# Orders at the seams of a four-layer decoder trunk, and unread columns of its first pooling tile

## The diff under test

Six things are changed. The first tile of each pooling layer leaves out its first columns: 16 in the z projection, the gated products and the output projection of layer 0; 16 in the u projection and 32 in the others in layer 1. VectorE's modulation pieces are placed one, two and one after the first three groups of a pooling tile (before: two and two after the second and the third). At the seam the squares and the statistics of item 1 come earlier, the keys and values of item 1 are projected there and not within item 0, and VectorE makes the odd half of its shifted activations. In the last layer the squares and the statistics of the final norm are moved by a step. In the last item two output projections of the item before it come ahead of the loop, and VectorE adds its squares one step earlier. At the very end ScalarE scales the second to last item after both norms of the last one.

```diff
+def skipped(l, t):
+    return ((0, 16), (16, 32))[l] if t == 0 else (0, 0)
...
-FILL = {0: (("rb", LAST - 1, 0), ("rb", LAST - 1, 1)), 1: (("rb", LAST - 1, 2), ("rb", LAST - 1, 3)),
-        2: (("rb", LAST - 1, 4),), 3: (("rb", LAST - 1, 5),), 4: (("rb", LAST - 1, 6),), 5: (("rb", LAST - 1, 7),),
-        6: (("rb", LAST, 0, 0), ("rb", LAST, 0, 1)), 7: (("st", "F", LAST - 1), ("rb", LAST, 0, 2), ("rb", LAST, 0, 3))}
+PRE = (("rb", LAST - 1, 0), ("rb", LAST - 1, 1))
+FILL = {0: (("rb", LAST - 1, 2), ("rb", LAST - 1, 3)), 1: (("rb", LAST - 1, 4),), 2: (("rb", LAST - 1, 5),),
+        3: (("rb", LAST - 1, 6),), 4: (("rb", LAST - 1, 7),), 5: (), 6: (("rb", LAST, 0, 0), ("rb", LAST, 0, 1)),
+        7: (("st", "F", LAST - 1), ("rb", LAST, 0, 2), ("rb", LAST, 0, 3))}
-Z_BANK = (0, 6, 2, 3, 0, 1, 6, 7)
+Z_BANK = (0, 6, 2, 3, 1, 0, 6, 7)
...
 def sq_at(i):
     if i < 0:
-        return {7: range(8)}
+        return {5: (0, 1, 2), 6: (3, 4, 5), 7: (6, 7)}
     if i + 1 < 8:
         return {2: (0, 1), 3: (2,), 4: (3, 4, 5), 5: (6,), 7: (7,)}
-    return {2: (0,), 3: (1,), 4: (2,), 5: (3,), 6: (4, 5), 7: (6, 7)}
+    return {3: (0, 1), 4: (2,), 5: (3, 4), 6: (5,), 7: (6, 7)}
...
# TensorE, pooling tiles
-                            i_ = pe.matmul(pb[:, b, :T], lhsT=w[:, k * 512 + j * 128:k * 512 + (j + 1) * 128],
-                                           rhs=h[:, k, :T], start=(k == 0), stop=(k == 7))
+                            i_ = pe.matmul(pb[:, b, ulo:T], lhsT=w[:, k * 512 + j * 128:k * 512 + (j + 1) * 128],
+                                           rhs=h[:, k, ulo:T], start=(k == 0), stop=(k == 7))
...
-                                           rhs=h[:, k, :T], start=(k == 0), stop=(k == 7))
+                                           rhs=h[:, k, zlo:T], start=(k == 0), stop=(k == 7))
...
-                                       rhs=m[:, kk, :T], start=(n == 0), stop=(n == 15))
+                                       rhs=m[:, kk, zlo:T], start=(n == 0), stop=(n == 15))
...
# TensorE, attention items
                         if u == 0:
-                            pe.wait_ge(s_h, H[(("B", i + 1), "h", 7)])
+                            pe.wait_ge(s_h, H[(("B", i + 1), "h", 6 if i == 0 else 7)])
+                            if i == 0:
+                                pe.wait_ge(s_hd, 4)
...
-                    if u == 1 and i - 1 >= 8:
+                    if u == 2 and i - 1 >= 8:
                         norm_sum(("st", "F", i - 1), ("F", i - 1))
-                    if 0 <= i + 1 < 8:
+                    if 0 <= i + 1 < 8 and i:
                         if u == K_AT:
                             k_group(i + 1, TB)
...
-                    if c == (0 if attn else 3) and i + 2 < NI:
+                    if c == 0 and i + 2 < NI:
                         norm_sum(("st", i + 2), ("B", i + 2))
...
+                if i < 0:
+                    k_group(1, TB)
+                    v_group(1, TB)
...
+            for key in PRE:
+                out_b(key[1], key[2])
             for u in range(8):
...
# ScalarE
+                    if u == 0 and i - 1 >= 8:
+                        for c in range(6, 8):
+                            act.wait_ge(s_rb, RB[(i - 1, c)])
+                            squares_b(("F", i - 1), c, xq[(i - 1) % 2])
-                    if u == 1 and i - 1 >= 8:
+                    if u == 2 and i - 1 >= 8:
...
-                for c in range(8):
+                for c in range(0, 8, 2 if i < 0 else 1):
                     if i + 2 < NI:
                         shifted(("B", i + 2), "h", c, h, layer_of(i + 2), TB)
...
                 if 8 <= i < LAST - 1:
-                    for c in range(4, 8):
+                    for c in range(4, 6):
                         act.wait_ge(s_rb, RB[(i, c)])
                         squares_b(("F", i), c, xq[i % 2])
...
-                    if hf == 1:
-                        x = xq[(LAST - 1) % 2][:, c, :]
-                        act.wait_ge(s_yp, c + 1)
-                        act.activation(out=x, in_=x, func=AF.Copy,
-                                       scale=vecs_sb[:, V_FG + c:V_FG + c + 1]).then_inc(s_yg, 1)
...
+            for c in range(8):
+                x = xq[(LAST - 1) % 2][:, c, :]
+                act.wait_ge(s_yp, c + 1)
+                act.activation(out=x, in_=x, func=AF.Copy, scale=vecs_sb[:, V_FG + c:V_FG + c + 1]).then_inc(s_yg, 1)
...
# VectorE
-                    if gi in (1, 2) and (l, t, 0) in VJOBS:
-                        ad_job(VJOBS[(l, t, 0)], 2 * gi - 2)
-                        ad_job(VJOBS[(l, t, 0)], 2 * gi - 1)
+                    if (l, t, 0) in VJOBS:
+                        for k in ((0,), (1, 2), (3,), ())[gi]:
+                            ad_job(VJOBS[(l, t, 0)], k)
...
-                    if u == 0 and i - 1 >= 8:
+                    if u == 1 and i - 1 >= 8:
                         add_squares(("F", i - 1), 1, xsq2, TB)
...
+                if i < 0:
+                    dve.wait_ge(s_mm, MM[("zb", 0, 7)])
+                    dve.wait_ge(s_tmp, TMP[(("B", 1), 7)])
+                    dve.wait_ge(s_ad, AD[("ad", 2, 5)])
+                    for c in range(1, 8, 2):
+                        dve.tensor_scalar(out=h[:, c, :], in0=xn[:, c, :], scalar1=gs[:, 16 + c:17 + c],
+                                          scalar2=mods[:, shift_col(2) + c:shift_col(2) + c + 1],
+                                          op0=ALU.mult, op1=ALU.add).then_inc(s_hd, 1)
+                    kv_out(1, TB)
+                    v_out(1, TB)
...
+            for key in PRE:
+                residual_b(key[1], key[2])
             for u in range(8):
...
+                if u == 6:
+                    add_squares(("F", LAST - 1), 0, xsq, TB)
+                    add_squares(("F", LAST - 1), 1, xsq2, TB)
```

More of the change, by code:

```diff
@@ L240, in build_nc @@
                 group(("t", i, 7), (7,))
+        if i < 0:
+            group(("k", 1), "p")
+            group(("v", 1), "p")
         for c in range(8):
@@ L246, in build_nc @@
                 group(("rb", i, c), (O_BANK[c],))
+    for key in PRE:
+        group(key, "p")
     for u in range(8):
@@ L291, in made @@
             return [("kv", c) for c in range(8)]
+        if f == ("B", 1):
+            return [("kv", c) for c in range(8)] + [("h", c) for c in range(0, 8, 2)]
         if f[0] == "B" and f[1] < 8:
@@ L389, in build_nc @@
         s_h = sem("s_h")
+        s_hd = sem("s_hd")
         s_u = sem("s_u")
@@ L594, in _ @@
                 nx = next_stage(l, t)
+                ulo, zlo = skipped(l, t)
                 for gi, g in enumerate(GORD):
@@ L617, in _ @@
                         for k in range(8):
-                            i_ = pe.matmul(pb[:, b, :T],
+                            i_ = pe.matmul(pb[:, b, zlo:T],
                                            lhsT=w[:, 4096 + k * 512 + j * 128:4096 + k * 512 + (j + 1) * 128],
-                                           rhs=h[:, k, :T], start=(k == 0), stop=(k == 7))
+                                           rhs=h[:, k, zlo:T], start=(k == 0), stop=(k == 7))
                         i_.then_inc(s_mm, 1)
@@ L644, in out @@
                         w = W[4 + kk // 8]
-                        i_ = pe.matmul(pb[:, b, :T], lhsT=w[:, (kk % 8) * 1024 + c * 128:(kk % 8) * 1024 + (c + 1) * 128],
-                                       rhs=m[:, kk, :T], start=(n == 0), stop=(n == 15))
+                        i_ = pe.matmul(pb[:, b, zlo:T], lhsT=w[:, (kk % 8) * 1024 + c * 128:(kk % 8) * 1024 + (c + 1) * 128],
+                                       rhs=m[:, kk, zlo:T], start=(n == 0), stop=(n == 15))
                         if n == 15:
@@ L888, in _ @@
                         if t == 0:
-                            act.activation(out=v[:, sl + j, 16:16 + HALO], in_=src[:, 0:HALO], func=AF.Identity,
+                            act.activation(out=v[:, sl + j, 16 + ulo:16 + HALO], in_=src[:, ulo:HALO], func=AF.Identity,
                                            scale=vsc[:, l * 16 + kk:l * 16 + kk + 1])
@@ L915, in _ @@
                         act.wait_ge(s_mm, MM[("z", l, t, g, j)])
-                        act.activation(out=sz[:, sl + j, :T], in_=pb[:, BANK[("z", l, t, g, j)], :T],
+                        act.activation(out=sz[:, sl + j, zlo:T], in_=pb[:, BANK[("z", l, t, g, j)], zlo:T],
                                        func=AF.Silu).then_inc(s_z, 1)
@@ L1034, in _ @@
                     expo(LAST, u + 1, 1)
[L1035 to L1039, removed]
+                for key in (FILL[u - 1] if u else PRE):
+                    if key[:2] == ("rb", LAST - 1):
+                        act.wait_ge(s_rb, RB[key[1:]])
+                        squares_b(("F", LAST - 1), key[2], xq[(LAST - 1) % 2])
             act.wait_ge(s_yf, YF[(LAST - 2, 7)])
@@ L1149, in _ @@
                     if t == 0:
-                        dve.memset(v[:, sl:sl + 4, 0:16], 0.0).then_inc(s_hal, 1)
```

(22 more changed lines are left out.)

## What the kernel has to compute

```python
for l in range(DEPTH):                               # DEPTH = 4, N_A = 2
    shift, scale, gate = jnp.split(c_act @ ada_w[l] + ada_b[l], 3, axis=-1)
    if l < N_A:
        h = modulate(rmsnorm(x, norm_g[l]), shift, scale)
        u, z = jnp.split(h @ a_w_in[l], 2, axis=-1)
        p = causal_multiscale_pool(u)                # trailing means over 2, 4, 8, 16 tokens, minus u
        y = (grouped(p, a_w_group[l]) * a_scale[l] * silu(z)) @ a_w_out[l]
    else:
        if l == N_A:
            kb, vb = shared_kv_blocks(x, ...)        # one K/V for both attention layers
        h = modulate(rmsnorm(x, norm_g[l]), shift, scale)
        q, z = jnp.split(h @ b_w_in[l - N_A], 2, axis=-1)
        o = window_attention(q, kb, vb, pos_bias, sinks)   # window 128
        y = (o * silu(z)) @ b_w_out[l - N_A]
    x = x + gate[:, None, :] * y
return rmsnorm(x, final_g)
```

## Where the time went without the edit

| | |
|---|---|
| time, median of 3 runs | 2473.85 us (2472.35 to 2581.92) |
| the profiled execution | 2474.51 us, span 2473.2 us |
| TensorE matmul busy | 2344.8 us, 95% |
| VectorE busy | 1698.4 us, 69% |
| ScalarE busy | 1357.7 us, 55% |
| the chain that ended last | TensorE 77%, VectorE 13%, issue 4%, ScalarE 3%, DMA 2% |

### One profiled run, no edit

One profiled execution on the slowest core, in us unless ns is written; L12 is line 12 of the kernel. 1 busy time (PEld: TensorE's weight loads), 2 busy tenths in 40 slices (PEclk: granted clock), 3 DMA queues, 4 the chain that ended last, 5 costly groups with the idle time before them and its releaser, 6 DMA issues.

```text
span 2473.2 us, 41013 instructions; the slowest of 8 cores (2467.0 to 2473.2 us)
## 1 busy us (share of the span) xinstructions
PE 2344.8 (95%) x13898; PEld 1148.9 (46%) x14022; DVE 1698.4 (69%) x2586; ACT 1357.7 (55%) x2054; POOL 52.1 (2%) x88
## 2 busy tenths in 40 slices
PE   2999999999999999999999999799999999999986
PEld 1444444444445444444444454344444444444444
DVE  0656665787788767888788873556666666777656
ACT  2544444444344543444434346777777677777764
POOL 1000000000000000000000000000000000000001
PEclk7999999999999999999999999899999999999998
DMA  9963433223327724223442366122333752233311
GB/s 178 171 138 68 103 89 89 56 77 98 96 47 188 146 62 98 46 69 81 98 83 50 78 145 173 69 103 103 106 129 132 178 140 70 103 120 120 134 72 69
DMA packets 50472, 258.25 MB, mean 104 GB/s; under 512 B 6624, under 2 KB 27104, under 8 KB 33120
## 3 DMA queue, kind: packets, MB, share of 16 engines
q1 hardware_dynamic: 40048, 181.70, 21.5%
q0 software_dynamic: 10224, 73.93, 19.1%
HBM read 257.05 MB, written 72.48 MB: 133 GB/s over the span
## 4 chain that ended last, share of the span: by engine, by line
PE 77%; DVE 13%; issue 4%; ACT 3%; DMA 2%; DVEq 0%; another core or an unknown queue 0%; POOL 0%; ACTq 0%; POOLq 0%
PE pb L645 16%; PE pb L612 14%; PE pb L618 12%; PE pb L707 8%; PE pb L746 8%; PE pb L725 8%; DVE sA L1169 3%; DVE m L1188 3%; PE pb L678 2%; PE pb L691 2%; PE pb L521 2%; DMA W<-ada 2%; DVE sB L1169 2%; DVE sB L1182 1%; DVE aux L1091 1%
## 5 line engine op out<-in xcount | busy, mean ns | idle before, releaser
L612 PE MATMUL pb<-h,W 128*128 128x476 bf16 (+1 forms) x2304 | 474.3, 365 | 10.8 <-DMA W<-wz 7.7
L645 PE MATMUL pb<-m,W 128*128 128x476 bf16 (+1 forms) x2304 | 469.9, 362 | 9.5 <-DVE m L1188 9.5
L618 PE MATMUL pb<-h,W 128*128 128x476 bf16 (+1 forms) x2304 | 471.5, 363 | 0.0
L612 PEld LDWEIGHTS pb<-h,W 128*128 128x128 bf16 x2304 | 225.4, 98 | 248.2 <-issue 15.7
L645 PEld LDWEIGHTS pb<-m,W 128*128 128x128 bf16 x2304 | 222.3, 97 | 250.8 <-issue 15.1
L894 ACT ACTIVATE v<-pb,vecs_sb 128x476 f32<-128x476 f32 (+1 forms) x256 | 167.4, 654 | 309.7 <-PE pb L612 309.5
L618 PEld LDWEIGHTS pb<-h,W 128*128 128x128 bf16 x2304 | 225.1, 98 | 234.7
L970 ACT ACTIVATE pe<-pb 128x1024 bf16<-128x1024 f32 x256 | 247.9, 1021 | 58.5 <-PE pb L678 55.8
L916 ACT ACTIVATE sz<-pb 128x476 bf16<-128x476 f32 (+1 forms) x288 | 159.4, 563 | 182.3 <-PE pb L618 178.4
L725 PE MATMUL pb<-h,W 128*128 128x512 bf16 x961 | 232.3, 382 | 11.8 <-ACT q L986 5.5
L746 PE MATMUL pb<-h,W 128*128 128x512 bf16 x1008 | 227.8, 381 | 11.3 <-ACT szb L1009 10.4
(11 more groups left out here) (131 smaller groups left out, 2364.3 us busy)
## 6 DMA issues: line engine op xcount, KB each, us to landing
xn<-x SPq DMA_DIRECT2D x16, 2048.0 KB, 9.0
xq<-x SPq DMA_DIRECT2D x16, 2048.0 KB, 8.8
aux<-adaT POOLq DMA_DIRECT2D x22, 1024.0 KB, 10.2
x<-xq SPq DMA_DIRECT2D x16, 1024.0 KB, 11.0
xA<-xT SPq DMA_DIRECT2D x8, 1904.0 KB, 9.3
x<-xA SPq DMA_DIRECT2D x16, 952.0 KB, 3.8
xA<-x SPq DMA_DIRECT2D x8, 1904.0 KB, 8.8
y<-xq SPq DMA_DIRECT2D x14, 1024.0 KB, 4.0
```

Of the source, the lines that this page charges most:

```text
L612: i_ = pe.matmul(pb[:, b, :T], lhsT=w[:, k * 512 + j * 128:k * 512 + (j + 1) * 128], rhs=h[:, k, :T], start=(k == 0), stop=(k == 7))
L618: i_ = pe.matmul(pb[:, b, :T], lhsT=w[:, 4096 + k * 512 + j * 128:4096 + k * 512 + (j + 1) * 128], rhs=h[:, k, :T], start=(k == 0), stop=( ...
L645: i_ = pe.matmul(pb[:, b, :T], lhsT=w[:, (kk % 8) * 1024 + c * 128:(kk % 8) * 1024 + (c + 1) * 128], rhs=m[:, kk, :T], start=(n == 0), sto ...
```

## A guess before measuring

The prediction took TensorE, busy for 95% of the span, as the bound. Five terms, 5 + 5 + 9 + 4 + 4, sum to 27 us, taking 2473.85 to 2447 us, range 2437 to 2459.

## On the chip

Run time went down by 0.81%.

The changed kernel takes 2453.08 us (median of 4 runs, 2452.05 to 2453.35) where the kernel before takes 2473.1 us in the same job: ratio 0.9919, 95% interval 0.9902 to 0.9936. The profiled execution spans 2451.6 us on its slowest core, before 2473.2 us.

What follows compares the result with a forecast made beforehand.

Steps and rivals of the forecast that it cites:

- Unread columns: First tiles of the pooling layers: 14336 columns dropped save 6.2 us, counted as 5 since layer 0's tile waits for weights.
- Modulation pieces off VectorE's last stretch in a pooling tile: Pooling tiles: one of four pieces leaves VectorE's work before the last group's products, cutting 9.5 us of waits by 5.
- Seam: Pooling to attention: split shifted columns (2.8 us), key and value projections filling the gap, and earlier statistics save 9 us.
- Statistics of the last layer: Last layer's attention items: statistics sums wait 10.6 us in 14 places; outside the end 4 us are saved.
- End: Program end: late statistics (3.7 us) and last norm's wait (4.2 us) shrink; late stores leave 4 of about 8 us.
- The strongest way to the other side: Closed gaps reopen on ScalarE and VectorE; postponed scaling queues all final stores behind itself, adding some 10 us: 2478 us.

## Afterwards

### Why the prediction was right, and where its steps failed

The forecast was 2447 us with a range of 2437 to 2459, and 2453.1 us were measured, 20 us less than before where 27 were forecast. The time lies in the range, but not because its terms held: of the five, one was right, two were too large or put together wrongly, and two moves that were to save 4 us each cost time.

The main cause of the gain, 8 to 12 of the 20 us, is one line of the diff that the list of changes does not name: the fifth and sixth gate projections trade their PSUM banks. With that line alone the kernel before went from 2473.9 to 2462.0 us, and with that line alone taken out of the change it went from 2453.1 to 2461.2 us. TensorE no longer waits 1.2 us, in each of six items of the last layer, for a bank that ScalarE reads late. The forecast's rows had the 10.4 us of this wait; it counted 3.6 of them, at the seam, and put them down to the earlier statistics. It did not ask what the new bank order was for, nor where the other 6.8 us lay. So luck has a share: the gain of the banks in the last layer, 7.8 us, stood in no term, and made up for terms that were too large. Without that line the changed kernel's 2461.2 us lie outside the range.

Step by step:

- *Unread columns, 5 us.* Right. The first tile of layer 1 became 3.7 us shorter; up to the second tile of layer 0 the kernel gained 3.4 us, of which 1.2 lay ahead of the first projection, where nothing was changed and runs differ by as much. That leaves some 5.9 us, close to the 6.2 us that 0.435 ns a column gave. Row for row: z projections of 476, 460 and 444 columns take 369.0 us for 1792, 25.5 for 128 and 24.7 for 128, so 206, 199 and 193 ns.
- *Modulation pieces off VectorE's last stretch in a pooling tile, 5 us.* Too large, and the mechanism is likely: the pieces are the only edit in these tiles, but they were not put back by themselves. The stretches of the tiles in question lost 0.7 and 2.2 us, 2.8 in all, as much as the wait for gated products fell (9.5 to 6.7 us). The other 6.7 us of the wait, of which the forecast had counted on some 2, stayed.
- *Seam, 9 us.* 7.1 us came, but not as a sum of parts. The forecast added half of ScalarE's shifted columns (2.8 us) to the key and value projections that fill the gap (3.5 us). Singly taken back they changed the seam by 0.1 and 0.3 us, less than the cores of one run differ there (71.0 to 73.5 us), and together by 4.2: with the projections in front of the scores ScalarE waits anyway, and with the columns split the gap is short anyway. The other 3 us or so come from the traded banks or, most likely, from the earlier statistics, either of which gives them: the banks alone brought 3.4, and with the old banks in the changed kernel the seam stayed as short. The forecast also had no term for the clock. At about the same mean granted clock, 0.93, the seam became 2.7 us shorter (76.2 to 73.5 us); the rest of the 7.1 us goes with a clock that was at its lower level, 1.2 GHz, for 3 to 10 us of the seam in place of 10 to 20.
- *Statistics of the last layer, 4 us.* Here the step itself failed: the move was to shorten the waits of the statistics sums, and it lengthened them (on core 5 from 6.9 to 9.3 us in all). The last layer did gain 6.4 us, but the traded banks alone brought 7.8 there, and the moved statistics cost 2: with the last layer's squares and statistics put back it took 426.6 us in place of 428.6. A step later the sum falls on a bank that VectorE still reads, and a wait of at most 0.7 us for squares became one of 1.3 us for a bank.
- *End, 4 us.* The sign was wrong. From the last gate projection on the kernel lost 1.2 us: the last item gained 1.8 us ahead of its half output projections, where two output projections of the item before it were put ahead of the loop (not put back by themselves), and the postponed scaling costs 3.0. TensorE's wait for the last norm did fall from 4.2 to 0.8 us, but in the changed kernel the stores, not the norm, end the program. The forecast deducted 4 from 8 us for the late stores of the item before the last. It missed that the last item's four stores stand behind them in the same queue: with the scaling back between the squares, the stretch from the last matmul of the output projections to the end went from 19.1 to 16.0 us.

The strongest way to the other side that the forecast named, gaps that reopen and stores that queue up, did occur, but at some 5 us and not at the 10 or more that were to eat the gain: with the last layer's statistics and the final scaling both put back, the kernel took 2448.2 us.

### What to carry to other kernels

When a matmul group waits for an engine's output that it does not read, ask which bank it writes and who still reads that bank; the cure may be an order of banks in which a late reader's bank is asked for last, at no cost in work. Before adding up the prices of several edits in front of one wait, ask what ends the wait once the first of them is in: two edits that shorten two branches of the same gap count once. Compare a stretch that holds a gap core by core, with the granted clock beside it. And at the end of a program follow the stores, in the order in which the queue holds them, and not the last sum.

### What the runs showed of the hardware that was not expected

Work that is moved into a gap can be dearer there, and the granted clock decides. On core 1 of the changed kernel the eight key matmuls of item 0, with TensorE at work before them, and its value matmuls took

```profile
1513.60 1.89 PE L556 MATMUL pb<-hkv,kvw 128*128 128x512 bf16 x8
...
1518.78 1.95 PE L564 MATMUL pb<-kvw,hkv 128*128 128x128 bf16 x32
```

and those of item 1, in the gap at the seam after TensorE had stood 3.76 us, 2.49 and 3.04 us, at a mean granted clock of 0.73 and 0.63. On core 3 they came after the same 3.76 us, but the clock was still full, and they cost no more than in item 0:

```profile
1545.36 1.89 PE L556 MATMUL pb<-hkv,kvw 128*128 128x512 bf16 x8 [3.76 <-ACT hkv L861]
1547.09 1.95 PE L564 MATMUL pb<-kvw,hkv 128*128 128x128 bf16 x32
```

The granted clock, in windows of the changed kernel at the seam, core 1 (us of the window, busy us and count of TensorE, its weight loads, VectorE, ScalarE, GpSimd, then the clock, the DMA share and GB/s):

```profile
1510.00:1530.00 20.00, 18.11 (x109) 9.06 (x108) 3.62 (x6) 8.70 (x16) 0.00 (x0) 1.00 0.68 243
1530.00:1550.00 20.00, 16.24 (x82) 8.01 (x81) 7.52 (x13) 15.59 (x23) 0.00 (x0) 0.93 0.01 1
1550.00:1570.00 20.00, 17.26 (x150) 8.63 (x147) 10.93 (x22) 14.20 (x18) 0.00 (x0) 0.82 0.59 211
1570.00:1590.00 20.00, 19.49 (x163) 9.77 (x160) 16.11 (x37) 14.51 (x22) 0.00 (x0) 1.00 0.01 2
```

and of the kernel before, core 4, whose gap was longer:

```profile
1540.00:1560.00 20.00, 11.87 (x49) 4.67 (x48) 6.02 (x10) 14.72 (x23) 0.00 (x0) 0.90 0.00 0
1560.00:1580.00 20.00, 12.65 (x82) 5.78 (x85) 7.91 (x15) 15.88 (x20) 0.00 (x0) 0.67 0.60 211
```

The clock was full on either side and fell to means between its two levels, 2.4 and 1.2 GHz, where TensorE had stood. Cores 1 and 3, in one execution and after the same standstill of 3.76 us, got a different clock right behind it. The Trainium skill's page "TensorE: Matmul & The Clock Gate" (Part 1: The HAM clock gate) says that the gate passes half of the pulses after an idle stretch and all of them again after sustained work; the trace agrees on core 1, with 2.49 us against 1.89 us for the same eight matmuls.
